# Hybrid decoder layer on 8 cores: sample group moved beside the second tile, gate rows spread by the load, buffers and engine choices moved

### What is the reference?

```
mod = silu(c) @ w_ada + b_ada                  # sh1, sc1, g1, sh2, sc2, g2
h = rms_norm(x) * (1 + sc1) + sh1
q, fz, i, g, gb, gc, hv = split(h @ w_in)      # 7 blocks of 512 columns
# HGRN2, 4 heads, state 128 x 128 each
logf = log(lb + (1 - lb) * sigmoid(fz)); k = (1 - lb) * sigmoid(-fz)
S_t = diag(f_t) S_(t-1) + k_t outer i_t;  o_t = S_t^T q_t   # chunkwise
o_rec = rms_norm_per_head(o) * g_onorm * silu(g)
# short convolution, width 3, over time
o_conv = gb * causal_conv3(gc * hv)
x = x + g1 * (concat[o_rec, o_conv] @ w_out)
h2 = rms_norm(x) * (1 + sc2) + sh2
x = x + g2 * (square(relu(h2 @ w_up)) @ w_down)
y = rms_norm(x) * g_final
```

### What does the change do?

- The sample is recorded in the second tile's mixer, after its first unit, and its output projection right after the first tile's; the last six adaLN blocks are recorded behind that and not ahead of the second tile.
- Gate rows are stored as 17 rows (prompt, 16 sample sequences) and spread over the partitions by the load; the selector matmuls and ScalarE copies go.
- The scaling multiply of norm1 for rows 4 to 15 and three of the decay multiplies of each unit go to GpSimd.
- The up blocks take W9, W10, W1, W0, W3, W4, W5, W2 in this order; buffer x3 lies elsewhere in memory, and norms and projections use other subsets of the x buffers.
- The assumed DMA rate of `arrange` is 0.295 and not 0.330, and the load of cB stands second and not first.

```diff
--- before.py
+++ after.py
@@ -15,7 +15,7 @@
 NCORES = 8
 
 
-MSKP, MSKS, R8, IDF, SELP, SELS, NCF = 0, 128, 256, 272, 400, 528, 656
+MSKP, MSKS, R8, IDF, NCF = 0, 128, 256, 272, 400
 
 ENGS = ["pe", "act", "dve", "pool", "sp"]
 
@@ -238,7 +238,7 @@
     def arrange(self):
 
         LAT = {"pe": 0.27, "act": 0.17, "dve": 0.15, "pool": 0.17, "sp": 0.05}
-        HBM = 0.330
+        HBM = 0.295
         for o in self.all:
             o.kids = []
             o.left = len(o.deps)
@@ -571,7 +571,7 @@
     yp_d = dout("yp", [2048, 1024]); ys_d = dout("ys", [128, 1024]); recp_d = dout("recp", [4, 128, 128])
     convp_d = dout("convp", [2, 512]); recs_d = dout("recs", [16, 4, 128, 128]); convs_d = dout("convs", [16, 2, 512])
     x1_d = nc.dram_tensor("x1", [2176, 1024], F32, kind="Internal").ap()
-    gate_d = nc.dram_tensor("gates", [3, 128, 1024], F32, kind="Internal").ap()
+    gate_d = nc.dram_tensor("gates", [2, 17, 1024], F32, kind="Internal").ap()
 
     P = Prog(nc)
     A = P.op
@@ -688,10 +688,9 @@
     cur[0] = shared_end
     uT = [place(f"uT{i}", [128, 512], BF16) for i in range(12)]
     W += [place(f"W{i}", [128, 8, 512], BF16) for i in (9, 10)]
+    x_at = cur[0]
+    xs_.append((place("x3", [128, 1024], region=False), x_at, x_at + 4096))
     uT += [place(f"uT{i}", [128, 512], BF16) for i in range(12, 32)]
-    for i in (3,):
-        x_at = cur[0]
-        xs_.append((place(f"x{i}", [128, 1024], region=False), x_at, x_at + 4096))
     P.pool("x", xs_)
     gfin_b = place("gfin", [128, 1024])
     G2 = place("G2", [128, 1024])
@@ -733,7 +732,9 @@
     for j in (0, 2, 1, 3):
         t, names = ADA[j]
         load_w(t[:, :, :], names, wv(wada_d, j * 512))
-    A("pool", f_dma(cB[:], cB_d[:, :], issue=0.9), w=["cB"], chan="auto", prio=-100000)
+        if j == 0:
+            A("pool", f_dma(cB[:], cB_d[:, :], issue=0.9), w=["cB"], chan="auto")
+    
     vloads = ((va[0:48, 0:128], bada_d.rearrange("(c p) -> c p", p=128)),
               (va[48:56, 0:128], lbnd_d.rearrange("r (h p) -> (r h) p", p=128)),
               (va[56:64, 0:128], wconv_d.rearrange("j (c p) -> (j c) p", p=128)[0:8]),
@@ -794,26 +795,30 @@
         A("sp", f_dma(row[0:17, :], bada_d[b_ * 512:(b_ + 1) * 512].partition_broadcast(17)), r=names, w=[row], chan="auto")
         A("pe", f_mm([(bk[0:17, :], scT[:, k, :], t[:, k, :], k == 0, k == 7) for k in range(8)]), r=names + ["scT"], w=[bk])
         A("dve", f_tt(row[0:17, :], bk[0:17, :], row[0:17, :], ALU.add), r=[bk, row], w=[row])
-        for q, sel in ((0, SELP), (1, SELS)):
-            bk = bank()
-            A("pe", f_mm([(bk[:, :], cF[0:17, sel:sel + 128], row[0:17, :], True, True)]), r=["cF", row], w=[bk])
-            if b_ < 6 and q == 0:
-                A("act", f_acopy(G1[:, half * 512:(half + 1) * 512], bk[:, :]), r=[bk], w=["G1"])
-            else:
-                gi = 0 if b_ < 6 else 1 + q
-                o = P.take("tmpo")
-                A("act", f_acopy(o[:, :], bk[:, :]), r=[bk], w=[o])
-                A("sp", f_dma(gate_d[gi][:, half * 512:(half + 1) * 512], o[:, :], nbytes=262144), r=[o], w=[f"gate{gi}{half}"], chan="out")
-
-
-    def norm_rows(src, sname, dst, dname, col):
+        gi = 0 if b_ < 6 else 1
+        A("sp", f_dma(gate_d[gi][:, half * 512:(half + 1) * 512], row[0:17, :], nbytes=34816), r=[row], w=[f"gate{gi}{half}"], chan="out")
+
+    def gate_rows(gi, dst, dname):
+
+        A("sp", f_dma(dst, gate_d[gi][0].partition_broadcast(128), nbytes=524288), r=[f"gate{gi}0", f"gate{gi}1"], w=[dname], chan="auto")
+
+    def gate_rows_s(gi, dst, dname):
+
+        A("sp", f_dma(dst, gate_d[gi][1:17].unsqueeze(1).to_broadcast([16, 8, 1024]), nbytes=524288),
+          r=[f"gate{gi}0", f"gate{gi}1"], w=[dname], chan="auto")
+
+
+    def norm_rows(src, sname, dst, dname, col, pool):
 
         c = st[:, col:col + 1]
         cn = f"st{col}"
         A("act", f_act(dst, src, AF.Square, accum=c), r=[sname, cn], w=[dname, cn])
         A("act", f_act(c, c, AF.Ln, scale=1.0 / 1024, bias=EPS), r=[cn], w=[cn])
         A("act", f_act(c, c, AF.Exp, scale=-0.5), r=[cn], w=[cn])
-        A("act", f_act(dst, src, AF.Copy, scale=c), r=[sname, cn], w=[dname])
+        if pool:
+            A("pool", f_tt(dst, src, c.to_broadcast([128, 1024]), ALU.mult, pool=True), r=[sname, cn], w=[dname])
+        else:
+            A("act", f_act(dst, src, AF.Copy, scale=c), r=[sname, cn], w=[dname])
 
     def turned(rows, h, hname, jsh, sample=False):
 
@@ -856,13 +861,13 @@
             for s in subs[p0:p0 + 2]:
                 x = get(s)
                 k = P.take("nb")
-                norm_rows(x[:, :], x, k[:, :], k, col0 + s)
+                norm_rows(x[:, :], x, k[:, :], k, col0 + s, 4 <= s < 16 and col0 == 0)
                 rows.append((k, subs.index(s) * 128))
             turned(rows, h, hname, jsh, sample=subs[0] == 16)
 
-    def norm1(subs, h, hname, after=()):
+    def norm1(subs, h, hname, after=(), xs=(0, 1)):
         def get_x(s):
-            x = P.take("x", (0, 1), "norm")
+            x = P.take("x", xs, "norm")
             A("sp", f_dma(x[:, :], x_rows(s)), r=after, w=[x], chan="auto")
             return x
         normed(subs, h, hname, 0, get_x, 0)
@@ -1010,7 +1015,7 @@
                 ti = turn("T", [0, 1])
                 A("dve", f_tt(Tt[ti][:], R_[:, cs(z)], U[:, cs(z)], ALU.add), r=[Rn, U], w=[f"T{ti}"])
                 if z < 3:
-                    A("dve", f_ts(R_[:, cs(z + 1)], Tt[ti][:], g8[:, z:z + 1], None, ALU.mult), r=[f"T{ti}", gn], w=[Rn])
+                    A("pool", f_tt(R_[:, cs(z + 1)], Tt[ti][:], g8[:, z:z + 1].to_broadcast([128, 128]), ALU.mult, pool=True), r=[f"T{ti}", gn], w=[Rn])
                 else:
                     A("dve", f_ts(S_, Tt[ti][:], x[:, 7:8], None, ALU.mult), r=[f"T{ti}", xn], w=[Sn])
             Sb = P.take("sb")
@@ -1058,7 +1063,7 @@
             A("sp", f_dma(x[:, :], x_rows(s)), r=t.mixn(after), w=[x], chan="auto")
             if t.kind == "s":
                 gx = P.take("x", xs, "mix")
-                A("sp", f_dma(gx[:, :], gate_d[0]), r=["gate00", "gate01"], w=[gx], chan="auto")
+                gate_rows_s(0, gx[:, :], gx)
                 gn = gx
             else:
                 gx, gn = G1, "G1"
@@ -1079,15 +1084,15 @@
         A("sp", f_dma(dst, o[0:nr, :], nbytes=nr * 2048), r=[o], chan="out")
 
 
-    def load_x1(s, sub=(0, 3), after=()):
-        x = P.take("x", sub, "norm" if sub == (0, 3) else "mix")
+    def load_x1(s, sub=(0,), after=()):
+        x = P.take("x", sub, "norm" if sub == (0,) else "mix")
         A("sp", f_dma(x[:, :], x1_d[s * 128:(s + 1) * 128, :]), r=[f"x1_{s}"] + list(after), w=[x], chan="auto")
         return x
 
-    def norm2(subs, h, hname):
-        normed(subs, h, hname, 16, load_x1, 17)
-
-    WUP = [9, 10, 0, 1, 2, 3, 4, 5]
+    def norm2(subs, h, hname, after=()):
+        normed(subs, h, hname, 16, lambda s: load_x1(s, (0,), after), 17)
+
+    WUP = [9, 10, 1, 0, 3, 4, 5, 2]
     WDN = [[6, 11, 12, 13], [14, 15, 7, 8]]
 
     def up(subs, h, hname):
@@ -1165,13 +1170,12 @@
             if mid is not None and i in mid:
                 mid[i]()
 
-    mixer(T[0], mid={3: lambda: norm1(T[1].subs, h1, "h1", ["W4"])})
+    mixer(T[0], mid={3: lambda: norm1(T[1].subs, h1, "h1", ["W2"], (0, 1, 2))})
     for b_ in (4, 5):
         ada(b_)
+    gate_rows(0, G1[:], "G1")
     for dh in range(2):
         load_w(W[7 + dh][:, :, :], [f"W{7 + dh}"], wv(wout_d, dh * 512))
-    for b_ in (10, 11, 6, 7, 8, 9):
-        ada(b_)
 
     def sample():
         norm1([16], hS, "hS")
@@ -1179,11 +1183,13 @@
         unit(TS, [0, 1, 2, 3], 0, 0, 0)
         conv_state(uco, ["uco"], 32, convs_d.rearrange("s j c -> (s j) c"))
 
-    mixer(T[1], mid={1: lambda: norm1(T[2].subs, h0, "h0", ["W6"])})
+    mixer(T[1], mid={0: sample, 1: lambda: norm1(T[2].subs, h0, "h0", ["W6"])})
     mixed(T[0])
-    mixer(T[2], mid={1: lambda: norm1(T[3].subs, h1, "h1"), 2: sample})
+    mixed(TS)
+    for b_ in (10, 11, 6, 7, 8, 9):
+        ada(b_)
+    mixer(T[2], mid={1: lambda: norm1(T[3].subs, h1, "h1")})
     mixed(T[1])
-    mixed(TS)
     for i in range(2):
         wup(i)
     mixer(T[3], mid={1: lambda: norm2(T[0].subs, h0, "h0")})
@@ -1191,21 +1197,21 @@
         wup(i)
     conv_state(ucarry, [f"ucarry_{c}" for c in range(4)], 2, convp_d[:, :])
     A("sp", f_dma(recp_d.rearrange("h k v -> k h v"), Sst[:, :].rearrange("k (h v) -> k h v", v=128), nbytes=262144), r=[f"Sst_{h}" for h in range(4)], chan="out")
-    mixed(T[2], (0, 1, 2), 0)
-    mixed(T[3], (0, 1, 2), 0)
+    mixed(T[2], (1, 2, 3), 0)
+    mixed(T[3], (1, 2, 3), 0)
     for dh in range(2):
         for a in range(4):
             wdn(dh, a)
-    A("sp", f_dma(G2[:], gate_d[1]), r=["gate10", "gate11"], w=["G2"], chan="auto")
+    gate_rows(1, G2[:], "G2")
     A("sp", f_dma(gfin_b[:], gfin_d.partition_broadcast(128)), w=["gfin"], chan="auto")
 
     tiles = [t.subs for t in T] + [[16]]
```

(9 more changed lines are left out.)

### Where does the old version spend its time?

One profiled execution on the slowest core, in us unless ns is written; L12 is line 12 of the kernel. 1 busy time (PEld: TensorE's weight loads), 2 busy tenths in 40 slices (PEclk: granted clock), 3 DMA queues, 4 the chain that ended last, 5 costly groups with the idle time before them and its releaser, 6 DMA issues.

```text
span 936.2 us, 14958 instructions; the slowest of 8 cores (926.1 to 936.2 us)
## 1 busy us (share of the span) xinstructions
PE 836.3 (89%) x4763; PEld 407.3 (44%) x4763; DVE 423.5 (45%) x850; ACT 378.1 (40%) x746; POOL 173.0 (18%) x180
## 2 busy tenths in 40 slices
PE   1199697999999989778899999999999899999996
PEld 1145333544557434333334444444444344444472
DVE  1257623786788768653233124330143523433141
ACT  4268452775596647541113025350133512330130
POOL 5010101112304444232231220011000222001111
PEclk9999878999999989899999999999999999999999
DMA  9999997653211856999989704040000331001111
GB/s 175 169 159 181 188 198 124 114 119 90 91 69 55 193 159 180 185 239 224 211 204 197 105 40 142 1 135 1 1 0 1 113 138 74 15 18 51 68 69 46
DMA packets 72717, 106.35 MB, mean 114 GB/s; under 512 B 3024, under 2 KB 58008, under 8 KB 72640
## 3 DMA queue, kind: packets, MB, share of 16 engines
q0 software_dynamic: 38624, 38.87, 29.9%
q1 hardware_dynamic: 34016, 66.52, 22.1%
HBM read 120.32 MB, written 23.92 MB: 154 GB/s over the span
## 4 chain that ended last, share of the span: by engine, by line
PE 70%; DMA 21%; issue 2%; DVE 2%; POOL 1%; ACT 1%; another core or an unknown queue 1%; SPq 0%; POOLq 0%; DVEq 0%; ACTq 0%
PE ps L483 69%; DMA W<-w_in 4%; DMA x<-x 4%; DMA SS<-srec 3%; DMA tmpo<-b_ada 3%; DMA x<-xp 2%; DMA XA<-w_ada 2%; DMA recp<-Sst 1%; PE ps L494 1%; DMA recs<-SS 1%; DMA gates<-tmpo 1%; ACT nb L513 1%; DVE tmpo L518 1%; POOL x L518 0%
## 5 line engine op out<-in xcount | busy, mean ns | idle before, releaser
L483 PE MATMUL ps<-h,W 128*128 128x512 bf16 (+1 forms) x2048 | 424.4, 364 | 5.5 <-DMA W<-w_in 5.5
L483 PEld LDWEIGHTS ps<-h,W 128*128 128x128 bf16 x2048 | 189.6, 99 | 212.9 <-issue 18.4
L483 PE MATMUL ps<-W,uT 128*128 128x512 bf16 x1088 | 237.8, 381 | 5.3 <-DVE tmpo L518 3.5
L513 ACT ACTIVATE sb<-ps 128x512 bf16<-128x512 f32 (+1 forms) x177 | 94.3, 538 | 252.7 <-PE ps L483 245.1
L518 POOL TENSOR_TENSOR x<-x,tmpo 128x512 f32<-128x512 f32 x68 | 89.1, 1315 | 457.5 <-DVE tmpo L518 455.1
L518 DVE TENSOR_TENSOR uT<-sb,ps 128x512 bf16<-128x512 bf16 (+1 forms) x160 | 96.0, 606 | 161.5 <-ACT sb L513 152.6
L483 PEld LDWEIGHTS ps<-W,uT 128*128 128x128 bf16 x1088 | 106.4, 98 | 133.1 <-issue 7.7
L513 ACT ACTIVATE nb<-x 128x1024 bf16<-128x1024 f32 x51 | 53.6, 1052 | 165.0 <-POOL x L518 138.1
L518 DVE TENSOR_TENSOR tmpo<-ps,G 128x512 f32<-128x512 f32 x66 | 45.4, 689 | 164.7 <-PE ps L483 144.7
L483 PE MATMUL ps<-W,mx 128*128 128x512 bf16 x256 | 62.6, 393 | 11.7 <-DMA x<-xp 9.3
L525 DVE TENSOR_SCALAR h<-ps,modT 128x256 bf16<-128x256 bf16 x128 | 44.3, 401 | 21.9 <-PE ps L494 21.7
(11 more groups left out here) (135 smaller groups left out, 620.5 us busy)
## 6 DMA issues: line engine op xcount, KB each, us to landing
x<-x SPq DMA_DIRECT2D x51, 512.0 KB, 4.9
x<-xp SPq DMA_DIRECT2D x32, 512.0 KB, 8.5
W<-w_up POOLq DMA_DIRECT2D x8, 1024.0 KB, 40.4
W<-w_down POOLq DMA_DIRECT2D x8, 1024.0 KB, 33.3
yp<-x SPq DMA_DIRECT2D x16, 512.0 KB, 2.7
W<-w_in POOLq DMA_DIRECT2D x7, 1024.0 KB, 58.9
XA<-w_ada POOLq DMA_DIRECT2D x6, 1024.0 KB, 13.5
W<-w_ada POOLq DMA_DIRECT2D x4, 1024.0 KB, 51.8
```

The source lines that it names most:

```text
L483: ins = e.matmul(_r(o_), lhsT=_r(l_), rhs=_r(r_), start=st, stop=sp_, skip_group_check=True)
L513: return _c(lambda e: e.activation(out=_r(out), in_=_r(in_), func=func, **kw), cost)
```

### How long did it take before?

| | us |
|---|---|
| median of 3 runs | 941.57 (936.48 to 946.72) |
| profiled execution, its own time | 937.73 |
| its span | 936.2 |
| span of the other cores | 926.1 to 935.2 |
| PE busy | 836.3 (89%) |
| DVE busy | 423.5 (45%) |
| ACT busy | 378.1 (40%) |
| POOL busy | 173.0 (18%) |

### Did it help?

New time over old: 0.964, so faster.

| | before | after |
|---|---|---|
| median, same chip | 939.94 us | 905.88 us |
| ratio, 95% interval | 1 | 0.964 (0.9586 to 0.9694) |
| span of the profiled slowest core | 936.2 us | 901.7 us |
| PE busy / idle (span less busy) | 836.3 / 99.9 us | 818.6 / 83.1 us |

The kernel became 3.6% faster, 34 us, twice the 16 us that were forecast and beyond the range. Half of the 34.5 us of span is TensorE work (17.7 us) and half is idle time (16.8 us).

The account below looks back on a forecast made before the run. The prediction took TensorE to bound the kernel almost everywhere past the first 50 us (busy 836 of 936 us). Its terms, -12 - 4 - 4 + 4 = -16 us, gave 926 us, range 908 to 944.

Parts of the forecast that it names:

- moving the sample and the adaLN blocks: Sample goes beside the second tile, six adaLN blocks behind it: waits for state and sample rows shrink, 4 us gained.
- Gate rows: TensorE's f32 matmuls that spread the gate rows go: 10 us of busy and 2 us of idle time gained.
- List and x buffers: Output projection's 11.7 us, mostly for x rows: a third buffer and a list for slower DMA gain 4 us.
- Work moved to GpSimd: Twelve normalising multiplies, about 2.5 us each, and 48 decay steps, mostly off the path: 4 us charged for late rows and states.
- The way to the other side: Late adaLN blocks share DMA with up weights, x rows, stores: some 20 us, ending near 950 us; chance slower 0.13.

### Why was the prediction right in its direction and wrong in its size?

**The main cause.** The sample reads and writes some 8 MB of state through three buffers, each store ahead of the next load. Before, its tail ran into the moment, near 371 us, at which the mixer frees its weight blocks and GpSimd issues five loads of w_up within 8.4 us. The last four state transfers, issued from then on, took 13.2 us in the median and not 3.5, and TensorE, whose list is fixed, stood behind them. The sample was moved beside the second tile, where the DMA share had been 0.34 (180 to 300 us), and the last six adaLN blocks behind it; there the worst state transfer takes 5.6 us. This order of recording alone made the kernel before faster by 2.05% (19 us); putting the old order back into the kernel after cost 2.4% (22 us). In every kernel with the old order the worst transfer took 15 to 18 us, in every one with the new order 5.6 to 6.3 us. The order is the larger part of the 34 us. Added to the kernel before one after another, the order gives 2.05%, the gate rows 0.9%, the GpSimd work with the buffers takes back 0.5% and the lower rate gives 1.2%; the two in the middle lie within the runs' noise.

Not all of it is the sample's. TensorE's idle time in the mean of the eight cores fell with the order alone from 21.2 to 9.1 us between 360 and 480 us, where the sample's tail had met the burst, and from 8.9 to 2.6 us between 120 and 180 us, where the adaLN blocks had stood and the sample had not; between 180 and 360 us it rose from 8.3 to 18.9 us. With the old order put back into the kernel after, the first two went from 7.6 to 28.0 and from 4.6 to 12.5 us. About a third of what the two stretches gave thus goes with the adaLN blocks that were taken out of the earlier one. The two moves were not run apart, so these shares are read from the traces and not shown by a run.

That the burst of up blocks, and not another load at that time, slows the state was not tried by holding the burst back; it rests on their times in four kernels with the old order. Nor does it need five blocks: the slowest state load of the kernel before, 15.3 us, was issued at 317 us, behind rows of x and beside a single block of w_up. The Trainium skill says ("DMA: Bandwidth & Descriptors", "Queues, rings and completion order") that every DMA engine takes turns, packet by packet, between the queues that have work. The trace agrees as far as it goes: between 366 and 410 us of the kernel before, the weights' queue held 58% of the engines' time and the other queue, with the state and the rows, 38%; in what order the packets went it does not show.

**The step that failed: moving the sample and the adaLN blocks, 4 us forecast, 19 measured.** The prediction had the mechanism, an emptier queue for the state, but sized it by the wait rows by name, 8.2 us for state and 3.8 us for the sample's rows, of which it took a third; for taking the adaLN blocks out of the stretch ahead it counted nothing. Three things were not in these rows. First, a late load also shows as a wait for the engine that copies it: with the old order put back into the kernel after, one wait of 13.5 us was named after ScalarE's copy of the state and another of 13.7 us after VectorE, which had waited for 34 KB of bias rows beside two adaLN blocks, and only 1.4 us after the state load. Second, after some of these waits TensorE works slowly. With the gate rows alone the granted clock was 0.83 between 360 and 420 us, where the kernel after has 1.00; eight matmuls of 512 columns took 3.57 us behind waits of 4.9 us (kernel before) and 6.1 us (rate alone lowered), and 1.89 us behind one of 3.8 us and elsewhere, which are the two levels, 1.2 and 2.4 GHz. The Trainium skill calls the throttled state the default and says that "activity releases the throttle" ("TensorE: Matmul & The Clock Gate", "What's actually happening"); these rows agree. Third, the wait rows of one profile are one outcome: taking 7 us of TensorE's work away ahead of that stretch made its waits larger, not smaller (idle between 360 and 540 us 38.9 us and not 23.3).

**Gate rows, 12 us forecast, 0 or some 8 measured.** The removal of the selector matmuls was read rightly (10.1 us busy, with their share of the wait for small tiles), but its worth hangs on the order. Alone in the kernel before it gave nothing (ratio 1.0017): TensorE's busy time fell by 7.2 us, and its idle time rose by more, both between 120 and 180 us and behind 360 us, for reasons that no run shows. With the new order it gave some 8 us, in intervals that overlap. The prediction added it as if it stood alone. (It also counted six stores of 34 KB; the kernel has four, which changes no term.)

**List and x buffers, 4 us forecast.** The list made for slower DMA is worth 11 us in the kernel after (with the old rate the waits for x rows are 18.3 us and not 11.2, for adaLN blocks 6.8 us and not nothing), and costs 15 us in the kernel before. No term of the sum had this size or this sign. The third x buffer was not run alone, and no clear gain of it shows: the waits for x rows went from 9.3 to 11.2 us on the slowest cores and from 10.5 to 8.5 us in the mean of the eight.

**Work moved to GpSimd, charged with 4 us.** The twelve multiplies took 1.9 us each, 23 us in all, not the 30 that were estimated from the adds, and a decay step 0.40 us on GpSimd and 0.28 us on VectorE, both in the median. In the kernel after with the old rate TensorE waited 4.3 us once for a row that GpSimd scaled, in the kernel after not at all. Neither this part nor the order of the up blocks nor the place of x3 was run alone. The kernel after with the old rate (0.976) differs from the kernel before with the order and the gate rows (0.9708) by just these parts, the x buffers and the load of cB; by the ratios they cost 5 us, but the intervals overlap, so they cost or give less than the runs can tell, at that rate.

**The way to the other side** was that the late adaLN blocks would crowd the up weights. They did run into them (DMA share 0.96 from 300 to 360 us, 0.66 before), but TensorE waited for none of the six late blocks in the kernel after, which landed 16.1 us after their issue in the median. There, loads of 1 MB that were asked for ahead could stand in a full queue; in the kernels with the old order a chain of 256 KB transfers through three buffers could not.

### What carries over to other kernels?

Look for the stretch in which the DMA is full, and ask which transfers there are links of a short chain (small buffers, a store ahead of each load): move those to a stretch with DMA to spare, and leave the bulk loads with long lead in the full one. Follow a wait to the transfer behind it before sizing it by the engine that it is named after. Here work saved ahead of the full stretch showed only once that was done. And where engines follow fixed lists, an assumed rate is not good or bad by itself: the same value cost 1.6% with one order and gave 1.2% with the other, so it is tried again after each reordering.

### What had not been expected of the hardware

256 KB state transfers, 3.5 us in the median over the kernel before, took 13.2 us in the median and up to 14.9 (four transfers) while five weight loads of 1 MB were issued on the other queue; with the gate rows or the rate changed alone the worst took 17.3 and 18.4 us. And GpSimd's multiply of 128 x 1024 f32 by a column into bf16 took 1,893 ns, against 1,148 ns for ScalarE's; its 128 x 128 multiply took 400 ns (medians).
